# Rotated heads one tile apart, and the first inputs of two stages fetched in the stage in front

### Which function is being tuned?

```python
u = rms_norm(h, norm_mix)
proj = u @ w_in                          # 1024 columns in, 6688 out
qkv = silu(centred_depthwise_conv(dn_qkv, dn_conv_w))
o_fwd = gated_delta_chunked(dq, dk_, dv_, g[:, :, 0], beta[:, :, 0])
o_bwd = flip(gated_delta_chunked(flip(dq), flip(dk_), flip(dv_), flip(g[:, :, 1]), flip(beta[:, :, 1])))
y_dn = (rms_norm(o_fwd + o_bwd, dn_out_norm) * silu(dn_z)) @ w_dn_branch
aq = apply_axial_rope(rms_norm(at_q, q_norm), ang)   # 8 heads
ak = apply_axial_rope(rms_norm(at_k, k_norm), ang)   # 2 heads
y_at = block_attention(aq, ak, av) @ w_attn_branch
h = h + (sigmoid(gate_dn) * y_dn + sigmoid(gate_at) * y_at) @ w_o
h = h + square(relu(rms_norm(h, norm_mlp) @ w_up)) @ w_down
h = h + sigmoid(rms_norm(h, norm_ple) @ w_ple_gate) * (pe @ w_ple)
```

### What does the change do?

The ten rotated tiles take places 20, 22, 24 and then 36 to 48 in steps of two, where three stood together at 20 to 22 and four at 38 to 41. The shares of the triangular solve are handed out with 5.8 us for a slot with a rotation and 13.6 us for another, instead of 5.2 and 13.0. The first set of inputs of the state passes gets a place in SBUF that is free in the projection too, and the projection's SyncE fetches it at the last tile: everything but the inverses once the rotated heads are stored, the inverses once they are stored themselves. In the state passes SyncE no longer waits for the first set; it issues the second and third set at once, then the first inputs of attention, and then the outputs. Attention starts without loading them. Buffers that were one tile with an index become one tile each (`k[:, z]` is now `k[z]`).

```diff
 def proj_tiles():
 
     order = [("ab", 0)] + [("qk", j) for j in range(2 * QKH)] + [("v", j) for j in range(VH)] + [("av", j) for j in range(AKV)]
-    order += [("z", 0), ("rope", 0), ("rope", 1), ("rope", 2)]
-    plain = [("z", j) for j in range(1, VH)] + [("gate", j) for j in range(2 * KT)]
-    late_rope = (38, 39, 40, 41, 44, 46, 48)
-    total = len(order) + len(plain) + len(late_rope)
+    plain = [("z", j) for j in range(VH)] + [("gate", j) for j in range(2 * KT)]
+    ropes_at = (20, 22, 24, 36, 38, 40, 42, 44, 46, 48)
+    total = len(order) + len(plain) + len(ropes_at)
     while len(order) < total:
-        if len(order) in late_rope:
-            order.append(("rope", 3 + late_rope.index(len(order))))
+        if len(order) in ropes_at:
+            order.append(("rope", ropes_at.index(len(order))))
         else:
             order.append(plain.pop(0))
     return order
...
-            room += 5200 if slot < N_IN + 2 and TILES_IN[slot - 2][0] == "rope" else 13000
+            room += 5800 if slot < N_IN + 2 and TILES_IN[slot - 2][0] == "rope" else 13600
...
+    def heads_are_stored(e):
+        for p in range(2):
+            e.wait_ge(rope_stored[p], 32 * (len(ropes) // 2))
...
+                    if t == N_IN - 1:
+                        heads_are_stored(e)
+                        load_state_inputs(e, 0, first, state_src, S.first_landed)
+                        e.wait_ge(S.first_zeroed, 1)
+                        e.wait_ge(S.u_stored, 32 + 32 * SPLIT)
+                        load_state_inverses(e, 0, first[5], d_u, S.first_landed)
                 for p in range(2):
                     e.wait_ge(out_stored[p], 16 * (len(plain) // 2))
-                    e.wait_ge(rope_stored[p], 32 * (len(ropes) // 2))
+                e.wait_ge(S.first_landed, 16 * 14)
...
+                heads_are_stored(e)
+                e.memset(first[5][:, :, :, :], 0.0).then_inc(S.first_zeroed, 1)
...
+def load_state_inputs(e, it, bufs, src, signal):
+
+    qT, k, v, decay, aqk, _ = bufs
+    d_qT, d_k, d_v, d_decay, _, d_aqk = src
+    for d in range(2):
+        i = it if d == 0 else NT - 1 - it
+        tok = slice(i * P, (i + 1) * P)
+        for ins in (e.dma_start(k[:, d].rearrange("p g c -> p (g c)"), d_k[tok, :]),
+                    e.dma_start(v[:, d].rearrange("p n c -> p (n c)"), d_v[tok, :]),
+                    e.dma_start(qT[:, d], d_qT[:, :, tok].rearrange("g p t -> p g t")),
+                    e.dma_start(decay[:, d].rearrange("p n t -> p (n t)"), d_decay[d, i].rearrange("n t -> (n t)").partition_broadcast(P)),
+                    e.dma_start(aqk[:, d].rearrange("p n t -> p (n t)"), d_aqk[i, d])):
+            ins.then_inc(signal, 16)
+
+
+def load_state_inverses(e, it, u_b, d_u, signal):
+
+    for d in range(2):
+        i = it if d == 0 else NT - 1 - it
+        for h in range(2):
+            own = slice(CH * h, CH * h + CH)
+            e.dma_start(u_b[own, d, :, own], d_u[d, i, :, own, :].rearrange("n s t -> s n t")).then_inc(signal, 16)
...
         def inputs_of(e, n):
-            it = n // QKH
-            e.wait_ge(landed[it % DEPTH], 16 * LOADS * (it // DEPTH + 1))
+            turn = n // QKH // DEPTH + (n // QKH % DEPTH > 0)
+            if turn > 0:
+                e.wait_ge(landed[n // QKH % DEPTH], 16 * LOADS * turn)
 
         with nc.Block() as block:
             @block.sync
@@ -1053,31 +1105,18 @@
                     z = it % DEPTH
                     if it >= DEPTH:
                         e.wait_ge(updated[1], QKH * (it - DEPTH + 1))
-                    for d in range(2):
-                        i = tile_at(it, d)
-                        tok = slice(i * P, (i + 1) * P)
-                        e.dma_start(k[:, z, d].rearrange("p g c -> p (g c)"), d_k[tok, :]).then_inc(landed[z], 16)
-                        e.dma_start(v[:, z, d].rearrange("p n c -> p (n c)"), d_v[tok, :]).then_inc(landed[z], 16)
-                        e.dma_start(qT[:, z, d], d_qT[:, :, tok].rearrange("g p t -> p g t")).then_inc(landed[z], 16)
-                        e.dma_start(decay[:, z, d].rearrange("p n t -> p (n t)"), d_decay[d, i].rearrange("n t -> (n t)").partition_broadcast(P)).then_inc(landed[z], 16)
-                        if it == 0:
-                            continue
-                        load_rest(it, d)
-                    if it == 0:
-                        e.wait_ge(S.zeroed, 1)
-                        for d in range(2):
-                            load_rest(it, d)
-
-                def load_rest(it, d):
-                    z, i = it % DEPTH, tile_at(it, d)
-                    for h in range(2):
-                        e.dma_start(u_b[half(h), z, d, :, half(h)], d_u[d, i, :, half(h), :].rearrange("n s t -> s n t")).then_inc(landed[z], 16)
-                    e.dma_start(aqk[:, z, d].rearrange("p n t -> p (n t)"), d_aqk[i, d]).then_inc(landed[z], 16)
-
-                load(0)
-                e.wait_ge(landed[0], 16 * LOADS)
+                    load_state_inputs(e, it, (qT[z], k[z], v[z], decay[z], aqk[z], None), src, landed[z])
+                    if it < DEPTH:
+                        e.wait_ge(S.zeroed, it)
+                    load_state_inverses(e, it, u_b[z], d_u, landed[z])
+
                 for it in range(1, DEPTH):
                     load(it)
+                d_q, d_keys, d_values = at_src
+                for h in range(2):
+                    e.dma_start(q_in[:, h].bitcast(F32), d_q[h].rearrange("n p t -> p n t")).then_inc(S.at_landed, 16)
+                e.dma_start(k_in[:, :, :].bitcast(F32), d_keys[0].rearrange("n p t -> p n t")).then_inc(S.at_landed, 16)
+                e.dma_start(v_in[:, :, :], d_values[:, :, 0:P]).then_inc(S.at_landed, 16)
...
-                for z in range(DEPTH):
-                    ins = e.memset(u_b[:, z], 0.0)
-                ins.then_inc(S.zeroed, 1)
                 for g in range(QKH):
                     ins = e.memset(state[:, g], 0.0)
-                ins.then_inc(S.zeroed, 1)
+                for z in range(1, DEPTH):
+                    e.memset(u_b[z][:, :, :, :], 0.0).then_inc(S.zeroed, 1)
...
-                load_queries(0)
-                load_keys(0)
-                load_values(0)
-                load_queries(1)
```

More of the change, by code:

```diff
@@ L415, with phase_proj @@
 SHARES = solve_shares()
-def phase_proj(core, io, ct, ring, u_hi, u_lo, cols, w_in, dst):
+def phase_proj(core, io, ct, ring, u_hi, u_lo, cols, w_in, dst, state_src):
     nc = core.nc
@@ L428, in phase_proj @@
              "rope_rooted", "rope_steps", "rope_scaled", "rope_hi", "rope_lo",
-             "solve_landed", "rest_landed", "unit_landed", "solve_steps", "wide_done", "rest_done", "u_stored")
+             "first_landed", "first_zeroed", "solve_landed", "rest_landed", "unit_landed", "solve_steps", "wide_done", "rest_done", "u_stored")
     S = type("Sems", (), {n: core.sem(n) for n in names})
@@ L457, in phase_proj @@
         big = lambda name: sb(nc, c2, "pj_" + name, [P, TOK])
+        with ExitStack() as c3:
+            first = state_inputs(nc, c3, "first")
         y, sq, r = big("y"), big("sq"), big("r")
-        s, tk, out = ([big(f"{n}{i}") for i in range(2)] for n in ("s", "tk", "out"))
+        s, tk = ([big(f"{n}{i}") for i in range(2)] for n in ("s", "tk"))
         cos, sin = big("cos"), big("sin")
+        out = [big(f"out{i}") for i in range(2)]
         ab_T = tk[1]
@@ L1012, in _, with state_inputs, phase_delta @@
                         rope_low(t - 2)
-def phase_delta(core, cols, src, dst):
+                heads_are_stored(e)
+                e.memset(first[5][:, :, :, :], 0.0).then_inc(S.first_zeroed, 1)
+    return first
+def state_inputs(nc, ctx, name):
+    t = lambda part, shape: sb(nc, ctx, f"{name}_{part}", [P, 2] + shape)
+    return (t("qT", [QKH, P]), t("k", [QKH, P]), t("v", [VH, P]), t("decay", [VH, P]), t("aqk", [VH, CH]), t("u_b", [VH, P]))
+def load_state_inputs(e, it, bufs, src, signal):
[16 more added lines that the diff above has]
+            e.dma_start(u_b[own, d, :, own], d_u[d, i, :, own, :].rearrange("n s t -> s n t")).then_inc(signal, 16)
+def phase_delta(core, cols, first, src, dst, at_src):
     nc = core.nc
-    d_qT, d_k, d_v, d_decay, d_u, d_aqk = src
+    d_u = src[4]
     UNITS, LOADS, RING, OUTS, DEPTH = NT * QKH, 14, 4, 3, 3
-    names = ("zeroed", "scaled", "w_full", "w_out")
+    names = ("zeroed", "scaled", "w_full", "w_out", "at_landed")
     S = type("Sems", (), {n: core.sem(n) for n in names})
@@ L1027, in phase_delta @@
         t = lambda name, n, shape: sb(nc, c2, "st_" + name, [P, n] + shape)
-        qT, k, v = t("qT", DEPTH, [2, QKH, P]), t("k", DEPTH, [2, QKH, P]), t("v", DEPTH, [2, VH, P])
-        decay, aqk, u_b = t("decay", DEPTH, [2, VH, P]), t("aqk", DEPTH, [2, VH, CH]), t("u_b", DEPTH, [2, VH, P])
-        knb, vb, kd, qd, nw = t("knb", 2, [4, P]), t("vb", RING, [4, P]), t("kd", RING, [4, P]), t("qd", RING, [4, P]), t("nw", RING, [4, P])
```

(70 more changed lines are left out.)

### Where does the old version spend its time?

How to read it: one execution, slowest core, us unless ns; L and a number is a source line. 1 busy time by engine, 2 the same in 40 slices (tenths; PEclk the granted TensorE clock), 3 DMA queues, 4 the chain that set the end, 5 groups by cost and what they waited for, 6 DMA issues and landing times. The chain is left out here.

```text
span 3042.9 us, 40696 instructions
## 1 busy us (share of the span) xinstructions
PE 2870.0 (94%) x17223; PEld 2430.7 (80%) x17223; DVE 1537.4 (51%) x2164; ACT 915.6 (30%) x1238; POOL 318.0 (10%) x418
## 2 busy tenths in 40 slices
PE   6999989997996999799999999999999999999999
PEld 5878878886785999688886788888888888888787
DVE  4556638995782443477753423333433433433732
ACT  4674432123440222244434502321111112112321
POOL 0000110000004666100002100100000000000200
PEclk8999999998997999899999999999999999999999
DMA  6227874226347565311125541111111111110121
GB/s 196 64 88 181 233 226 128 78 82 190 119 128 199 169 183 147 125 36 36 35 76 195 205 145 61 35 42 35 40 37 35 42 35 35 42 35 28 57 63 50
DMA packets 304516, 299.65 MB, mean 98 GB/s; under 512 B 53494, under 2 KB 258880, under 8 KB 303568
## 3 DMA queue, kind: packets, MB, share of 16 engines
q1 hardware_dynamic: 297840, 261.47, 28.9%
q0 software_dynamic: 6496, 35.59, 3.5%
HBM read 205.67 MB, written 84.79 MB: 95 GB/s over the span
## 5 line engine op out<-in xcount | busy, mean ns | idle before, releaser
L176 ACT ACTIVATE w_hi<-w_stage 128x1024 fp32r<-128x1024 f32 x149 | 157.2, 1056 | 930.4 <-PE psum L1637 928.7
L1637 PE MATMUL psum<-x_hi,w_hi 128*128 128x512 f32 (+1 forms) x1536 | 386.3, 360 | 7.6 <-issue 4.7
L1637 PE MATMUL psum<-x_lo,w_hi 128*128 128x512 f32 (+1 forms) x1536 | 383.7, 358 | 0.0
L1637 PE MATMUL psum<-x_hi,w_lo 128*128 128x512 f32 (+1 forms) x1536 | 383.2, 358 | 0.0
L701 PE MATMUL psum<-u_hi,w_hi 128*128 128x512 f32 (+1 forms) x1272 | 344.7, 380 | 7.5 <-PEq L218 7.5
L1920 DVE TENSOR_TENSOR tail_h<-tail_h,psum 128x1280 f32<-128x1280 f32 x136 | 202.1, 1486 | 248.9 <-PE psum L1637 248.9
L701 PE MATMUL psum<-u_lo,w_hi 128*128 128x512 f32 (+1 forms) x1272 | 321.1, 361 | 0.0
L701 PE MATMUL psum<-u_hi,w_lo 128*128 128x512 f32 (+1 forms) x1272 | 319.8, 360 | 0.0
L1637 PEld LDWEIGHTS psum<-x_hi,w_hi 128*128 128x128 f32 x1536 | 256.2, 188 | 53.9 <-issue 7.8
L1637 PEld LDWEIGHTS psum<-x_lo,w_hi 128*128 128x128 f32 x1536 | 255.6, 188 | 45.5
L1637 PEld LDWEIGHTS psum<-x_hi,w_lo 128*128 128x128 f32 x1536 | 255.5, 188 | 45.5
(11 more groups left out here) (217 smaller groups left out, 3943.6 us busy)
## 6 DMA issues: line engine op xcount, KB each, us to landing
w_stage<-in_w_in_dram SPq DMA_DIRECT2D x53, 512.0 KB, 4.9
w_stage<-in_w_up_dram SPq DMA_DIRECT2D x32, 512.0 KB, 4.2
w_stage<-in_w_down_dram SPq DMA_DIRECT2D x32, 512.0 KB, 3.7
dc_rows<-rows_gc_beta SPq DMA_DIRECT2D x40, 256.0 KB, 6.2
gates<-pj_out SPq DMA_DIRECT2D x16, 640.0 KB, 2.9
st_v<-dn_v SPq DMA_DIRECT2D x20, 512.0 KB, 6.3
st_decay<-rows_decay SPq DMA_DIRECT2D x20, 512.0 KB, 6.7
dn_o<-st_ob SPq DMA_DIRECT2D x80, 128.0 KB, 2.0
```

Of the source, the lines that this page charges most:

```text
L176: e.activation(self.hi[:, J % 2, :] if out is None else out, src, ACT.Copy).then_inc(self.high_done, 1)
L1637: ins = e.matmul(acc_chunk(core, t % 2, c), wt[:, k, cols], x(k)[:, n0:n1], start=(k == 0 and n == 0), stop=(k == n_k - 1 and n == 2))
```

### How fast was the old version?

| what | us |
|---|---|
| median of 3 runs (lowest, highest) | 3044.26 (3043.36, 3045.45) |
| the profiled execution, its time | 3044.7 |
| the profiled execution, its span | 3042.9 |
| TensorE busy | 2870.0 (94%) |
| VectorE busy | 1537.4 (51%) |
| ScalarE busy | 915.6 (30%) |
| last matmul group of the projection starts | 925.00 |
| first transfer of the state passes issued | 932.29 |
| first matmul of the state passes starts | 955.31 |
| first transfer of attention issued | 1260.31 |
| first matmul of attention starts | 1269.42 |

### Faster or slower?

Run time went down by 1.5%.

| | before | after |
|---|---|---|
| median of 4 runs (lowest, highest), us | 3043.81 (3042.68, 3045.45) | 2997.56 (2997.15, 2999.99) |
| ratio after to before, 95% interval | | 0.985 [0.9834, 0.9865] |
| span of the profiled execution, us | 3042.9 | 2995.9 |

The change saves 46 us. Four marks on TensorE cut both traces into stretches (start of the last projection matmul, of the first and last matmuls of the state passes, of the first one of attention). The sum of the differences, -47.0 us, is that of the spans.

What follows compares the result with a forecast made beforehand. The prediction took TensorE to bound the projection stage wherever nothing interrupts it. Its terms, 44 - 3 + 4 + 9 = 54 us (spacing, fuller VectorE, state passes, attention), gave 2990 us, between 2972 and 3012.

Steps and rivals of the forecast that it cites:

- Adjacent rotated tiles cost 44 us, 41 of them to be had: Projection: TensorE falls 9, 9 and 26 us short where rotated tiles are adjacent; spacing them removes nearly all 44 us.
- 3 us off for a fuller VectorE: Projection: a VectorE filled more tightly takes 3 us off the 44 us gained by spacing.
- strongest rival: Overfilled VectorE delays weight splits: 44 us return, inverses 10 us later, output stall adds 15; 3060 us; chance of slower 0.02.
- The state passes start 15 us earlier: Start of state passes: first inputs already there let TensorE start some 15 us earlier, though inverses must be stored, then fetched.
- Most of that is given back through the output stores: State passes: first output store queues behind 8 and 4.6 MB, 42 us; fourth unit waits; 4 us of gain kept.
- Attention starts 9 us earlier: Start of attention: first scores no longer wait for keys from transfers issued at 1260.3; 9 us go.

### Why was the prediction right, and which terms were off?

The main cause of the gain of 46 us, or 1.5% (3043.81 to 2997.56, ratio 0.985 [0.9834, 0.9865]), is the order of the tiles: with the rotated tiles one place apart and nothing else changed, the kernel took 3001.47 us, ratio 0.9865 [0.9848, 0.9881]. Everything else in the change adds only about 4 us to that. The changed kernel with the old shares of the triangular solve (the part of it that VectorE does in the slot of each tile) took 2991.43 us, so the early fetches add some 10 us to the order's gain and the larger shares cost some 6; both are near the width of the intervals, and the traces say the same (spans of 3000.5 us with the order alone, 2987.5 with the fetches as well, 2995.9 with all of it). Against the order alone, the changed kernel's trace is 17.0 us shorter between projection and state passes and 8.9 in front of attention, but 12.7 longer in the projection and 9.6 in the state passes. The prediction of 2990 us (2972 to 3012) had the direction and the mechanisms, and its main term is the main cause; that the sum comes within 8 us is partly luck, since the gain from the spacing was put 5 us too low and the cost of a fuller VectorE 9 us too low, and the two offset each other. Its terms came out so:

- **Adjacent rotated tiles cost 44 us, 41 of them to be had.** The prediction counted the matmuls that were missing in three stretches at a pace of 5.0 per us. The reason holds: TensorE waited 36.5 us for the squares and roots of neighbouring rotated tiles, and these waits are gone. The size does not quite. With the order alone the projection's last matmul starts 49.1 us earlier (925.5 to 876.4): TensorE's idle time falls by 35 us, and its matmuls take 14 us less, at a granted clock of 1.00 instead of 0.97. The 5 us that the count lacked lie mainly in its first stretch, 380 to 550 us, where 5.0 per us was too slow a pace: there the order alone starts 891 matmuls instead of 805, 5.24 per us, so that stretch was 16 us short and not 9. In the changed kernel only 36.4 us of the 49.1 are left.
- **3 us off for a fuller VectorE.** The prediction took 3 us off because VectorE gets larger shares. This is the step that was sized worst: it is 12 us. With the old shares in the changed kernel the projection's last matmul starts 12.0 us earlier, and TensorE's waits for the low weights fall from 11.1 us, in four waits, to 0.4. Three of them, 5.0 us in all, are VectorE falling behind. TensorE takes 14.1 us for a plain tile (ScalarE took over two of them 14.08 us apart, at 651.76 and 665.84 us of the old trace). A slot with three steps of the solve and a weight's split of 1.22 us takes VectorE 14.9 to 15.1 us, and that with either shares; but the 0.6 us more per slot added up, from slot to slot, until one slot got a fourth step and took 18.7 us, and 4.35 of the 5.0 us are the wait behind it. The fourth wait, 6.1 us, is for a weight that landed late. The prediction's own strongest rival named VectorE's part in this, and its sum should have taken more of it.
- **The state passes start 15 us earlier.** The gap in front of them is 9.8 us shorter. The fetch itself earned what was forecast: with the same order and the old shares the gap is 37.0 us without the early fetches and 22.5 with them, 14.5 less. What the sum left out is that a projection without its waits catches up with the solve. In the kernel before, the store of the inverses was issued 16.2 us before the last projection matmul (909.3 and 925.5); with the order alone it comes 1.1 us behind it (877.5 and 876.4), and the gap grows from 29.8 to 37.0 us. The prediction said that the inverses must be stored and fetched before the stage ends, but gave it no price of its own. In the changed kernel the solve ends only 1.7 us before the last projection matmul (887.4 and 889.1), the inverses are asked for at 895.75, and the next stage's first transfer is issued at 904.13.
- **Most of that is given back through the output stores.** This held, in size and cause. The state passes take 308.0 us instead of 299.8, TensorE stands for 8.7 us in one place, and ScalarE waits 14.8 us for the first output store, which the prediction had seen queued behind the later inputs and those of attention. Fetching attention's inputs late brings the stage to 299.7 us, and six output buffers under the same full queue to 298.4, so it is the reuse of a buffer whose store is queued behind 4.6 MB that nobody needs yet. The Trainium skill's page "DMA: Bandwidth & Descriptors", section "Queues, rings and completion order", says that each DMA engine consumes the descriptors of one ring in ring order; the trace agrees, with landing times of up to 12.7 us for a store that takes 1.8 us at the least. The sum kept 4 us for the start and the stop together; they came to 1.6 (9.8 less 8.2). Between the kernels that share order and old shares they come to 3.3: 14.5 less 11.2 (309.6 us for the state passes with the early fetches, 298.4 without).
- **Attention starts 9 us earlier.** 9.0 us: 14.3 us between the last matmul of the state passes and the first of attention became 5.3, and what is left is the meeting of the stages.

Added up, 36.4 + 9.8 - 8.2 + 9.0 = 47.0 us between the two traces, 7 less than the 54 forecast: 4.6 of them lie in the projection, 2.4 at the state passes.

What stays open is how the larger shares make one weight land late near 768 us (a wait of 6.1 us of the 11.1). Its request stands behind four swaps whose issue took 19.33 us in a stretch in which the solve is stored and fetched; with the old shares the swaps go out before that fetch and take 5.70 us. The other kernels fall on the same sides: 17.15 and 14.91 us, behind the fetch, with late inputs for attention and with six output buffers, which keep the larger shares, and 5.94 us, ahead of it, with the order alone. That this order is the reason was read from the traces and not tried by itself.

### What carries over to other kernels?

Tiles that share single buffers along a long chain over several engines are best kept a cheap tile apart: here the order alone was worth 43 us (3044.47 to 3001.47). But ask what the faster stage catches up with: here it was the solve, which had had 16 us to spare and then held the next stage's start. A fetch for a later stage, put in front of the first output stores, can come back as a stop where there are fewer output buffers than units that run while the queue drains; put it behind the stage's rush of transfers, or give the stage more output buffers (8 and 9 us here). And work that fills an engine's gaps must be handed out by the tile's real period less what the engine owes each tile, with the instructions' measured times and with an eye on what whole steps and carried room add up to: 0.6 us more per slot delayed the stage by 12 us. That holding back a fourth step alone would have saved part of them was not tried.

### What did the runs show of the hardware that was not expected?

Issuing a transfer can take long itself. Four swap transfers of a tile took SyncE 2.42 us to issue in the old kernel (at 737.59 us), 3.48 us in one place of the changed one (715.18 us), and 19.33 us in another (737.22 us), 10.10 of them for the first alone; all transfers behind them in SyncE's program, a weight among them, were asked for that much later. The Trainium skill's page "DMA: Bandwidth & Descriptors", section "Issuing engines are not separate DMA queues", says that transfers started by different engines run interleaved on the same 16 DMA engines. The 19.33 us behind GpSimd's fetch of the solve, and the 5.70 ahead of it in the kernel with the old shares, fit that. But the fetch alone is not the reason: the 2.42 us of the old kernel lie 5.7 us behind the start of the same fetch. There SyncE had issued nothing for 11 us, where in the changed kernel it had issued two stores and a weight in some 2 us before. What exactly held the issue is not shown.

After TensorE's stop of 8.7 us in the state passes, the clock granted to it was 0.50 from 950 to 955 us, which is the lower of its two levels, 1.2 GHz, and 0.79 as the mean of the next 5 us. The matmuls right behind the stop ran slower: a group of eight that took 1.10 us at 937.72 us took 1.97 at 950.75. What this adds to the stop cannot be read apart: the state passes are 8.3 and 9.6 us shorter in the two kernels without it. The windows:

```profile
945.00:950.00 5.00, 0.00 (x0) 0.00 (x0) 0.00 (x0) 0.00 (x0) 0.00 (x0) 0.69 0.96 271
950.00:955.00 5.00, 4.25 (x28) 3.91 (x30) 0.23 (x1) 1.27 (x5) 0.00 (x0) 0.50 0.19 55
955.00:960.00 5.00, 5.00 (x56) 4.36 (x52) 2.22 (x9) 0.45 (x2) 0.77 (x2) 0.79 0.00 0
```
